# A first product opened in two halves, and VectorE's work beside stick-breaking attention in a written order

### What is the reference?

```python
c_act = jax.nn.silu(c)
mod = c_act @ w_ada[l] + b_ada[l]
sh1, sc1, gt1, sh2, sc2, gt2 = [m[:, None, :] for m in jnp.split(mod, N_MOD, axis=-1)]
h = rms_norm(x, g_norm_mix[l]) * (1.0 + sc1) + sh1
proj = h @ w_in[l]                      # fq fk fv, f_logit, sq sk sv
fox_out = forgetting_attention(fq, fk, fv, log_fcum)
sb_out = stick_breaking_attention(sq, sk, sv)
x = x + gt1 * (mixed @ w_out[l])        # mixed: both, normalized by head
h2 = rms_norm(x, g_norm_ffn[l]) * (1.0 + sc2) + sh2
x = x + gt2 * peer_layer(h2, ...)       # 128 gathered experts for each token
```

### What does the change do?

- The tiles win 0 and ada 3 are loaded in halves of four rows of blocks, in the order win 0 first half, ada 3 both halves, win 0 second half.
- The first product is opened: for each of its four column groups the first four of eight steps are issued as a part of their own, two groups before the sum of ada 3 over partitions and two behind it; the second parts follow. The four groups lie in four banks, and each is copied out by itself, half by ScalarE and half by VectorE.
- VectorE takes all eight rows of ada 3 and ada 4 instead of six; the first scale is closed between the rows of ada 1.
- Beside the eight groups of the two products after the values, VectorE's rows and split pieces stand in a written list (`beside`), ahead of the stick-breaking step of their group, instead of in `o.behind`.
- win 4 goes to slot 1, ada 6 and win 5 to slot 2.

```diff
-ROWS_BY_VECTOR = {4: 6, 5: 6, 6: 6, 7: 6, 8: 8, 9: 8, 10: 6}
+ROWS_BY_VECTOR = {4: 8, 5: 6, 6: 6, 7: 6, 8: 8, 9: 8, 10: 6}
...
+        def landed(lane, tile, n):
+
+            if tile.halves:
+                lane.wait_ge(tile.halves[n], "here")
+            else:
+                lane.wait_ge(TILE[tile.s], ("tile", tile.index))
...
+        ada[3].halves = ONE["ada3a"], ONE["ada3b"]
+        win[0].halves = ONE["win0a"], ONE["win0b"]
         plan_in(1, 1, 1)
         plan_in(2, 2, 0)
         plan_ada(4, 3)
         plan_in(3, 0, 1)
         plan_ada(5, 3)
-        plan_ada(6, 1)
-        plan_in(4, 2, 0)
+        plan_in(4, 1, 0)
+        plan_ada(6, 2)
         plan_ada(7, 3)
-        plan_in(5, 1, 1)
+        plan_in(5, 2, 1)
...
-            for _ in range(3):
+            for _ in range(2):
                 load_next()
+            do.load_half(win[0], 0)
+            do.load_half(ada[3], 0)
+            do.load_half(ada[3], 1)
+            do.load_half(win[0], 1)
+            o.loaded += 2
             do.condition()
             do.narrow_parts("wf", wf, 8)
             do.square_x()
             shift0, scale0, shift1, scale1 = (at(b) for b in range(4, 8))
-            do.ada_columns(0, ada[0], shift0)
+            by_vector, by_tensor = range(0, 6), range(6, 8)
+            do.ada_sums(0, ada[0], by_vector)
+            do.ada_begin(0, ada[0], shift0, by_tensor)
+            do.ada_end(0, ada[0], shift0)
             rsqrt("x", r1, ss, tmp2, 1.0 / D, 1e-6, ("ss",))
             do.scale_x()
             x_banks = {}
             for c in range(0, 8, 2):
                 x_banks[c] = bank()
                 do.turn_x(c, x_banks[c])
-            do.ada_columns(1, ada[2], scale0)
+            do.ada_sums(1, ada[2], by_vector)
+            do.ada_begin(1, ada[2], scale0, by_tensor)
+            do.ada_end(1, ada[2], scale0)
             do.ada_close(0, 0, shift0)
-            do.ada_columns(2, ada[1], shift1)
+            do.ada_sums(2, ada[1], by_vector[:2])
             do.ada_close(1, 2, scale0)
             do.scale_half(0)
+            do.ada_sums(2, ada[1], by_vector[2:])
+            do.ada_begin(2, ada[1], shift1, by_tensor)
+            do.ada_end(2, ada[1], shift1)
+
+
+            first_u = [bank(), at(4), at(5), bank()]
+            o.filling.update(u[0] for u in first_u)
+
+            def first_part(c, ks):
+                do.fm(win[0], c, first_u[c], (), True, ks)
+
             do.put_x(0, x_banks[0])
+            split_piece(win[0])
             do.put_x(2, x_banks[2])
-            do.ada_columns(3, ada[3], scale1)
+            split_piece(win[0])
+            do.ada_close(2, 1, shift1)
+            do.ada_sums(3, ada[3], range(0, 4))
+            do.ada_sums(3, ada[3], range(4, 8))
+            for c in range(0, 2):
+                first_part(c, range(0, 4))
+            do.ada_end(3, ada[3], scale1)
             o.used.update(ada[j].index for j in range(4))
             load_on()
-            do.ada_close(2, 1, shift1)
+            split_piece(win[0])
             do.ada_close(3, 3, scale1)
             do.scale_half(1)
             split_piece(win[0])
+            for c in range(2, 4):
+                first_part(c, range(0, 4))
             do.put_x(4, x_banks[4])
-            split_piece(win[0])
             do.put_x(6, x_banks[6])
-            split_piece(win[0])
-            split_piece(win[0])
 
             def forget_gates():
                 u = bank()
@@ -631,12 +668,18 @@
             do.masks()
             gate = forget_gates()
             later_split(win[1])
+            later_rows(4)
+            later_split(win[2])
             do.zero_q("S", ("x turned", 6))
-            fm_tile(win[0], lambda u, c: do.put_q("S", win[0], c, u), parts=True)
+            tick(2)
+            for c in range(4):
+                first_part(c, range(4, 8))
+                do.put_first(win[0], c, first_u[c])
+                tick(c < 2)
+            o.filling.clear()
+            close_tile(win[0])
             next(gate)
             do.zero_q("F", ("forget",))
-            later_split(win[2])
-            later_rows(4)
             fm_tile(win[1], lambda u, c: do.put_k("S", win[1], c, u), hook=lambda: next(gate, None))
             for _ in gate:
                 pass
@@ -685,26 +728,41 @@
                         do.sb_third(i - 2, values["sb"])
                     yield
 
-            later_close(4)
             later_split(win[3])
             sbk = stick_breaking()
 
             def step_sb():
                 next(sbk, None)
 
-            hooks = [lambda: None, lambda: None, step_sb, step_sb]
+            hooks = [lambda: close_rows(4), lambda: None, step_sb, step_sb]
             tm_tile(win[2], lambda u, t: do.put_tokens(VS[t], win[2], t, u), hook=lambda: hooks.pop(0)())
             do.note("v sb")
-            later_rows(5)
-            later_rows(6)
-            later_close(5)
-            later_split(win[4])
-            fm_tile(win[3], lambda u, c: do.put_q("F", win[3], c, u), hook=step_sb, n=3)
-            later_close(6)
-            later_rows(7)
-            later_split(win[5])
-            later_close(7)
-            fm_tile(win[4], lambda u, c: do.put_k("F", win[4], c, u), hook=step_sb, n=3)
+
+            def row(j, k, n):
+                return lambda: do.ada_rows(j, k, n)
+
+            def close(j):
+                return lambda: close_rows(j)
+
+            def piece(t):
+                return lambda: split_piece(t)
+
+
+            beside = [(row(5, 0, 4),), (row(5, 4, 2), piece(win[4])), (piece(win[4]), piece(win[4]), close(5)), (piece(win[4]), row(6, 0, 2)),
+                      (row(6, 2, 4),), (row(7, 0, 2), close(6)), (row(7, 2, 4),), (piece(win[5]), piece(win[5]))]
+
+            def beside_group():
+                for step in beside.pop(0):
+                    step()
+                step_sb()
+
+            while o.behind:
+                tick()
+            fm_tile(win[3], lambda u, c: do.put_q(win[3], c, u), hook=beside_group)
+            fm_tile(win[4], lambda u, c: do.put_k("F", win[4], c, u), hook=beside_group)
+            for _ in range(2):
+                split_piece(win[5])
+            close_rows(7)
...
-            def fm(tile, c, u, x, parts):
+            def fm(tile, c, u, x, parts, ks=range(8)):
                 for name in x:
                     pe.wait_ge(VE, name)
-                freed(u)
+                start, stop = ks[0] == 0, ks[-1] == 7
+                if start:
+                    freed(u)
                 w, j = block(c), c % 2
-                names = [("fm", tile.index, c)] + [("used", tile.index)] * (c == 3)
+                names = [("fm", tile.index, c)] * stop + [("used", tile.index)] * (stop and c == 3)
                 dense(PS[u[0]][:, j * 256:(j + 1) * 256], tile,
                       lambda k: three((tile.hi[:, k, w], tile.lo[:, k, w]), (XH[:, k, :], XL[:, k, :])),
-                      range(8), True, True, names, parts)
+                      ks, start, stop, names, parts)
...
-            def ada_columns(n, tile, u):
-                b, acc = u[0], LNV[:, 1, halves(n % 2)]
+            def ada_begin(n, tile, u, ks):
+
                 pe.wait_ge(VE, "silu")
-                pe.wait_ge(TILE[tile.s], ("tile", tile.index))
+                landed(pe, tile, ks[-1] // 4)
                 for c in range(4):
-                    mm(PS[b][:, c:c + 1], [(tile.w[:, k, block(c)], silu_c[:, k:k + 1]) for k in (6, 7)])
+                    mm(PS[u[0]][:, c:c + 1], [(tile.w[:, k, block(c)], silu_c[:, k:k + 1]) for k in ks])
+
+            def ada_end(n, tile, u):
+
+                acc = LNV[:, 1, halves(n % 2)]
                 pe.wait_ge(VE, ("columns sum", n))
                 pe.wait_ge(ONE["k1"], "here")
                 for c in range(4):
-                    mm(PS[b][:, 4 + c:5 + c], [(acc[:, block(c)], ones[:, 0:1])], ("columns", n), ("used", tile.index))
...
+            def put_first(tile, c, u):
+                act.wait_ge(TE, ("fm", tile.index, c))
+                act.wait_ge(GE, ("zero", "S"))
+                e.activation(QS[0:64, 2 * c, :], PS[u[0]][0:64, c % 2 * 256:c % 2 * 256 + 256], ACT.Copy, scale=0.125).then_inc(
+                    *SE.up(("free", *u)))
...
-            def ada_columns(n, tile, u):
-                dve.wait_ge(TILE[tile.s], ("tile", tile.index))
+            def ada_sums(n, tile, ks):
+                landed(dve, tile, ks[-1] // 4)
                 if n > 1:
                     dve.wait_ge(TE, ("columns", n - 2))
-                sums_of(LNV[:, 1, halves(n % 2)], tile, range(6), ("columns sum", n))
+                sums_of(LNV[:, 1, halves(n % 2)], tile, ks, ("columns sum", n))
...
+            def load_half(t, n):
+                if t.before_w is not None:
+                    sp.wait_ge(TE, ("used", t.before_w.index))
+                k = slice(4 * n, 4 * n + 4)
+                e.dma_start(t.w[:, k, :], t.src[:, k, :]).then_inc(*t.halves[n].up())
```

(48 more changed lines are left out.)

### What does the profiler show before the change?

One profiled execution on the slowest core, in us unless ns is written; L12 is line 12 of the kernel. 1 busy time (PEld: TensorE's weight loads), 2 busy tenths in 40 slices (PEclk: granted clock), 3 DMA queues, 4 the chain that ended last, 5 costly groups with the idle time before them and its releaser, 6 DMA issues.

```text
span 1508.2 us, 17375 instructions
## 1 busy us (share of the span) xinstructions
PE 1342.0 (89%) x6358; PEld 946.0 (63%) x6358; DVE 1076.6 (71%) x2029; ACT 534.4 (35%) x1038; POOL 394.7 (26%) x337
## 2 busy tenths in 40 slices
PE   6999989799998777777777799999999999999997
PEld 5877565356554322323322258879888788898896
DVE  6677779767787888888655566587656679876664
ACT  2433236332222212213211154535434355454440
POOL 1200034444344445454434202101111043001110
PEclk8899999999999999999999999999999999999999
DMA  9665679999999999999999984345455544456440
GB/s 364 253 216 205 241 281 396 396 419 417 409 421 416 420 421 421 415 421 417 417 422 421 413 314 169 112 140 199 171 209 179 171 137 143 140 203 213 170 168 28
DMA packets 116661, 433.18 MB, mean 287 GB/s; under 512 B 6864, under 2 KB 7120, under 8 KB 83552
## 3 DMA queue, kind: packets, MB, share of 16 engines
q0 software_dynamic: 36864, 268.45, 43.2%
q1 hardware_dynamic: 79424, 162.51, 30.5%
q10 hardware_dynamic: 288, 1.11, 0.2%
HBM read 431.00 MB, written 1.05 MB: 286 GB/s over the span
## 4 chain that ended last, share of the span: by engine, by line
PE 56%; DMA 21%; DVE 14%; ACT 5%; issue 2%; POOL 1%; SPq 1%; DVEq 0%; ACTq 0%; POOLq 0%
PE PS L1519 33%; DMA EB<-in_experts,EI 18%; PE PS L1740 5%; PE PS L1741 5%; DVE EB L2593 4%; PE PS L1502 3%; PE PS L1715 3%; PE PS L1515 1%; DMA W<-in_w_ada 1%; DVE WL L2265 1%; PE PS L1500 1%; PE PS L1577 1%; PE PS L1755 1%; ACT BIG L2076 1%; ACT L2070 1%
## 5 line engine op out<-in xcount | busy, mean ns | idle before, releaser
L2872 POOL DMA_INDIRECT EB<-in_experts,EI x256 | 299.4, 1170 | 496.7 <-PE PS L1741 313.0
L2593 DVE CUSTOM_DVE_ANT_0 EB<-EB,Y 128x1024 f32<-128x1024 f32 x256 | 313.0, 1224 | 115.0 <-DMA EB<-in_experts,EI 114.2
L1740 PE MATMUL PS<-EB,BIG 128*128 128x512 f32 x512 | 277.3, 624 | 118.3 <-ACT BIG L2076 118.3
L2265 DVE TENSOR_TENSOR WL<-W,WH 128x1024 fp32r<-128x1024 f32 x216 | 281.1, 1351 | 91.5 <-ACT WH L1898 89.0
L1741 PE MATMUL PS<-EB,BIG 128*128 128x512 f32 x512 | 266.5, 602 | 0.0
L1740 PEld LDWEIGHTS PS<-EB,BIG 128*128 128x128 f32 x512 | 89.9, 194 | 253.6 <-ACT BIG L2076 186.1
L1898 ACT ACTIVATE WH<-W 128x1024 fp32r<-128x1024 f32 x216 | 213.5, 1048 | 73.4 <-PE PS L1515 67.6
L1519 PE MATMUL PS<-XH,WH 128*128 128x256 f32 x736 | 212.7, 289 | 4.3 <-ACT BIG L1922 1.8
L1519 PE MATMUL PS<-XL,WH 128*128 128x256 f32 x736 | 207.9, 283 | 0.0
L1519 PE MATMUL PS<-XH,WL 128*128 128x256 f32 x644 | 182.0, 283 | 0.0
L1741 PEld LDWEIGHTS PS<-EB,BIG 128*128 128x128 f32 x512 | 99.3, 194 | 126.3 <-issue 126.3
(11 more groups left out here) (350 smaller groups left out, 1818.6 us busy)
## 6 DMA issues: line engine op xcount, KB each, us to landing
W<-in_ffn_w SPq DMA_DIRECT2D x32, 2048.0 KB, 8.9
W<-in_w_ada SPq DMA_DIRECT2D x12, 2048.0 KB, 13.0
W<-in_w_in SPq DMA_DIRECT2D x6, 2048.0 KB, 14.7
W<-in_hy_w_in SPq DMA_DIRECT2D x6, 2048.0 KB, 10.9
W<-in_gla_w_in SPq DMA_DIRECT2D x6, 2048.0 KB, 7.9
W<-in_w_out SPq DMA_DIRECT2D x2, 2048.0 KB, 8.8
W<-in_w_query SPq DMA_DIRECT2D x2, 2048.0 KB, 21.7
W<-in_w_query SPq DMA_DIRECT2D x4, 1024.0 KB, 8.6
```

The costliest lines, as they stand in the source:

```text
L1740: e.matmul(PS[u[0][0]][:, :], DG[i], rows_up[:, 1024:1536], start=start, stop=stop)
L2265: e.tensor_tensor(tile.lo[:, k, :], tile.w[:, k, :], tile.hi[:, k, :].bitcast(F32), ALU.subtract).then_inc(*VE.up(("lo", tile.index, n)))
L2593: e.tensor_tensor_reduce(out=u, in0=u, in1=Y[:, s // 128, :], scale=1.0, scalar=0.0, op0=ALU.mult, op1=ALU.add, accum_out=dots[:, s:s + 1] ...
L2872: e.indirect_dma_start(out=EBUF[i], out_offset=None, in_=A["experts"][:, :], in_offset=bass.IndirectOffsetOnAxis(ap=EI[:, t, j:j + 1], axi ...
```

### How long did it take before?

| | |
|---|---|
| time, median of 3 runs | 1512.27 us (1510.31 to 1513.99) |
| profiled execution: own time | 1510.12 us |
| profiled execution: span | 1508.2 us |
| busy: TensorE / VectorE / ScalarE / GpSimd | 1342.0 / 1076.6 / 534.4 / 394.7 us |
| TensorE's granted clock, 40 to 50 us and 60 to 70 us | 0.50 and 1.00 of full speed |
| share of TensorE in the chain that ended last | 56% |

### Faster or slower?

The edit saved 0.6% of the run time.

| | before | changed |
|---|---|---|
| median (lowest to highest, runs) | 1511.29 us (1510.19 to 1513.99, 4) | 1502.02 us (1501.53 to 1503.13, 4) |
| profiled execution, span | 1508.2 us | 1500.1 us |

The ratio is 0.994, with a 95% interval of 0.9925 to 0.9956: about 9 us less. The forecast was 1503 us.

The account below looks back on a forecast made before the run. The prediction took TensorE to set the pace over the first 215 us. It summed 4 us (opened first product), 3 (written order) and 1.8 (slots) to about 9 us saved, giving 1503 us, range 1497 to 1510.

Parts of the forecast that it names:

- the opened first product: First product: half of its 96 matmuls move into time in which TensorE waited; ends at 52 to 55 us, about 4 us gained.
- the price: VectorE: eight rows instead of six and two split pieces ahead put the second modulation half about 4 us later, near 42 us.
- TensorE carries its lead to the end: First 215 us: TensorE sets the pace, so time saved there should reach the end almost whole.
- The term of the written order: Stick-breaking stretch: TensorE's waits for VectorE and ScalarE come to about 4 us; the written order should remove 3.
- The term of the slots: Second output tile: the other slots free its place one product earlier, so TensorE's wait of 1.8 us goes.

### Why was the prediction right, and where its sum was not?

**The main cause is the opened first product.** The opening alone took the kernel from 1512.46 to 1506.29 us (ratio 0.996, 0.9945 to 0.9974), of about 9 us in all. In the profiles the product ends 5.0 us earlier with the opening alone and the query product, far behind it, begins 4.6 us earlier. The forecast had said that half of the product moves into time in which TensorE waited for the fourth modulation tile, at the price of a later second modulation half (near 42 us), that the second halves start near 46 us and that the product ends at 52 to 55 us. The trace gives 42.2, 46.9 and 52.4 us. VectorE's two more rows, which the forecast counted as part of the price, took no more time: eight rows took 0.49 + 5.55 us, six had taken 0.49 + 5.67, in which two single rows had taken 1.64 us each beside a subtraction on GpSimd and the others 0.75. What moved the modulation was that the rows started at 33.8 instead of 29.3 us, behind the two pieces. The size depends on the clock of the execution: the whole product ended at 57.7 us at a granted clock of 0.50 and at 55.5 where it was 1.00 from 36 to 48 us, the opened one at 51.4 to 52.7.

**That TensorE carries its lead to the end was right for the most part.** In the changed kernel the query product begins 8.2 us earlier than before (180.04 against 188.25), the first gather of an expert is issued at 193.1 instead of 201.3 us, and the span is 8.1 us shorter. In the second profile of the same kernel only 6.7 of 9.1 us arrive, and in the profiles of the five other versions 0.9 to 3.3 us are missing at the end. Part of it is the clock: behind a wait of 2.6 us for ScalarE, which both profiles of the changed kernel have, the granted clock was 1.00 in the first and 0.74 and 0.83 from 206 to 214 us in the second. With one profile for a version, the rest can't be told from the scatter between executions.

**The term of the written order (3 us) failed.** The step was: waits removed in the stick-breaking stretch are time gained. They were removed, and the lead over the kernel before grew from 6.7 us, at the end of the values product ahead of the stretch, to 11.2 us in the first part of the product behind it; at the end of that product it was 6.5 us again. All eight profiles, stretch by stretch of TensorE's work, show where this comes from (us; "lists" is the whole change with rows and pieces taken from the lists as before, "written order" the four profiles that have it, with and without the opening and the new slots):

| | before | opening alone | opening and rows of ada 4 | lists | written order |
|---|---|---|---|---|---|
| end of the first product to end of the stick-breaking values product | 29.15 | 29.14 | 27.65 | 27.57 | 27.60 to 27.68 |
| from there to the end of the first part of the forgetting values product | 57.56 | 59.17 | 56.62 | 56.57 | 53.06 to 53.07 |
| from there to the end of that product | 14.88 | 14.85 | 14.88 | 14.88 | 19.05 to 20.96 |

The written order gains 3.5 us in the second row against the lists and loses 4.2 to 6.1 in the third. (The 59.17 of the opening alone hold a stretch at a low clock, told below.) The written order puts all four pieces of the last input tile (win 5) at its very end. VectorE's timeline of the changed kernel:

```profile
128.71 4.63 DVE L2333 TENSOR_TENSOR WL<-W,WH 128x1024 fp32r<-128x1024 f32 x4 [3.10 <-ACT WH L1962]
133.45 0.69 DVE L2416 TENSOR_TENSOR GV<-GV,PS 128x512 f32<-128x512 f32 x1
134.25 0.49 DVE L2363 TENSOR_SCALAR LNV<-W,ST 128x512 f32<-128x512 f32 x1
134.77 5.48 DVE L2365 SCALAR_TENSOR_TENSOR LNV<-W,ST,LNV 128x512 f32<-128x512 f32 x7
```

VectorE itself waits 3.10 us there, for ScalarE, which has to round the pieces first. ScalarE and the load of that tile, in the changed kernel:

```profile
117.54 0.37 SPq L3003 DMA_DIRECT2D W<-in_w_in  x1
127.63 3.89 ACT L1962 ACTIVATE WH<-W 128x1024 fp32r<-128x1024 f32 x4
```

This load landed 8.0 us after its issue. With the opening and the rows of ada 4 alone the tile is issued 3.8 us earlier, and ScalarE starts when it lands:

```profile
113.78 0.37 SPq L2988 DMA_DIRECT2D W<-in_w_in  x1
121.75 2.01 ACT L1947 ACTIVATE WH<-W 128x1024 fp32r<-128x1024 f32 x2 [1.84 <-DMA W<-in_w_in]
```

The slot of the tile is free when ada 6 is closed, and the written order closes it only in its sixth group. So the pieces are late by their place in the order and by the later load; no run separates the two. With the written order and the old slots the load was as late (116.5 us), so the slots are not the cause.

TensorE, at the same place, is ready for those eight rows of ada 8 at 138.4 us and gets them at 140.3, after it had already waited 1.15 us for the bank that VectorE emptied at 133.45:

```profile
134.28 0.30 PE L1735 MATMUL PS<-MR 128*128 128x128 f32 x1 [1.15 <-DVE GV L2416]
...
140.30 1.13 PE L1560 MATMUL PS<-LNV,K 128*128 128x512 f32 x2 [1.86 <-DVE LNV L2365]
142.02 0.47 PE L1735 MATMUL PS<-MR 128*128 128x128 f32 x1 [0.60 <-DVE BIG L2451]
142.29 0.74 PE L1736 MATMUL PS<-BIG 128*128 128x128 f32 x2
...
148.76 0.43 PE L1736 MATMUL PS<-BIG 128*128 128x128 f32 x2
```

Three waits of 3.6 us in sum, and behind them the clock: the same pair of matmuls takes 0.74 us at 142.3 and 0.43 at 148.8, and the granted clock was 0.75 on the mean from 140 to 144 us. Two levels make that mean, 1.2 and 2.4 GHz. So the lead is lost twice, as a wait and as slow matmuls behind it. The Trainium skill, "TensorE: Matmul & The Clock Gate", section "HAM oscillation — how this bites in real kernels", describes a kernel whose waits for transfers drop TensorE to the low clock, so that the next matmuls start slow. The profiles here agree in that the low clock follows idle time; the waits are for VectorE, and the longest is 1.9 us. With rows and pieces taken from the lists again (and the new slots kept), VectorE splits the tile in two pairs, no such gap comes, and the kernel took 1502.9 us (ratio 0.9934): the written order is worth nothing that these runs resolve.

VectorE at the same place in the kernel that has only the opening and the rows of ada 4, with the old lists and slots:

```profile
128.83 2.36 DVE L2318 TENSOR_TENSOR WL<-W,WH 128x1024 fp32r<-128x1024 f32 x2 [1.53 <-ACT WH L1947]
131.29 0.69 DVE L2401 TENSOR_TENSOR GV<-GV,PS 128x512 f32<-128x512 f32 x1
...
133.27 5.47 DVE L2350 SCALAR_TENSOR_TENSOR LNV<-W,ST,LNV 128x512 f32<-128x512 f32 x7
```

Here the rows of ada 8 are through at 138.7 us, 1.5 us earlier, and TensorE, which comes for them at 140.7, 2.3 us later than in the changed kernel, does not wait. The Trainium skill, "PSUM — Partial Sum Buffer", section "Engine vs sequencer instructions", calls VectorE's queue a strict FIFO. Both timelines agree: what stands last in the list is what the next product waits for.

**The term of the slots (1.8 us) had the wrong reason.** The step was: the new slots let the second tile of w_out be loaded one product earlier, so that TensorE no longer waits for it. The wait did fall, from 1.8 us to none or 0.7, but with the old slots it fell as well: to 0.5 us with the opening alone, to 0.7 with the opening and the rows of ada 4, and to none with the written order. The tile is issued about 10 us earlier with the new slots, at 142.5 instead of 152 us or so, yet in the changed kernel it lands at 160.8 us: it stands in a queue behind two other tiles of 2 MB while the DMA moves 387 GB/s. In the kernel before and in the two versions with old slots and old lists TensorE comes to the tile 8.0 us after its issue; it landed 9.8 us after it before, and 8.5 and 8.7 in the two versions. So the transfer took less time; why, stayed open. No run shows a gain from the slots: 0.9943 without them, 0.994 with them.

**What the sum left out made up for part of it: VectorE's eight rows of ada 4.** The forecast gave them no term. TensorE no longer multiplies two rows of that tile, which in the kernel before stand in its chain as four matmuls of 512 columns:

```profile
77.82 1.72 PE PS L1500 x4
```

The table above shows what this is worth: the stretch that ends with the stick-breaking values product took 29.1 us in the two profiles with six rows and 27.6 to 27.7 in the six with eight, 1.5 us less. The tile is also closed in the first half of the values product, so that the next tile of w_ada is issued at 71.1 us and not at 75.5 as with the opening alone. The opening with these rows took 1503.05 us (ratio 0.9946), the whole change beside it on the same chip 1503.37 us (0.995). The intervals of the opening alone and of the two parts overlap, so their distance of 0.0014, about 2 us, is not resolved by the times; no run has the rows alone. In the traces the query product began at 183.6 us with the opening alone and at 179.8 with both. Of these 3.8 us, 1.5 are the multiplications and 0.8 a shorter wait for a copy by ScalarE; most of the rest is the clock of one execution, since the opening alone ran at 0.88 and 0.70 from 92 to 100 us and both together at 1.00.

So the time came out close to the forecast, 1502.0 against 1503 us, but not by the forecast's sum. In the profiles before and after, the lead of 8.2 us at the query product is made of 5.2 us from the first product (forecast: 4), 1.5 from the multiplications of ada 4 (no term), nothing from the written order, which gained 4.5 us and gave back 4.7 (forecast: 3), and 1.7 from the wait for the output tile (forecast: 1.8, by slots that it did not need). That these differences cancelled was luck.

### What carries over to other kernels?

Split an accumulating product at the point where its inputs come late, and issue the ready half ahead of the wait: here that alone was worth 6 of 9 us. Follow a lead along several milestones, not only to the end of the stretch that was rearranged: an order that clears the waits inside a stretch by putting one engine's work at its end hands them to the next product. Count each small transfer of work between engines in the sum: two rows moved off the engine that sets the pace were worth 1.5 us in every profile, where the rewritten order was worth nothing that the runs resolve.

### What did the runs show of the hardware?

Waits of TensorE of 1.1 and 1.9 us, in three of four profiles with a third of 0.3 to 0.6 us behind them, spread over 8 us with work between them, were followed by a granted clock below 1.00 in all four profiles with the written order (0.83, 0.85, 0.66 and 0.73 from 140 to 150 us). In the four profiles without it the clock was 1.00 there, with waits of 0.7 to 0.9 us. In the kernel before, a single wait of 2.1 us at 97.5 us was followed by 1.00 in all slices; with the opening alone a wait of the same length was followed by 0.88 and 0.70 in the two slices of 4 us from 92 to 100 us. The same order of instructions up to the end of the first product ran at 0.50 in one execution (the kernel before) and at 1.00 in another (all but the opening) from 36 to 48 us, worth 2.2 us at the end of the first product, so a term of one or two microseconds can't be read from one pair of profiles.
